# First down projection: eight output tiles in eight PSUM banks, and another order of its weight chunks

**Profile.** One profiled execution on the slowest core, in us unless ns is written; L12 is line 12 of the kernel. 1 busy time (PEld: TensorE's weight loads), 2 busy tenths in 40 slices (PEclk: granted clock), 3 DMA queues, 4 the chain that ended last, 5 costly groups with the idle time before them and its releaser, 6 DMA issues.

```text
span 438.0 us, 7481 instructions; the slowest of 8 cores (435.6 to 438.0 us)
## 1 busy us (share of the span) xinstructions
PE 425.2 (97%) x2814; PEld 349.7 (80%) x2814; DVE 278.3 (64%) x481; ACT 229.9 (52%) x421; POOL 36.4 (8%) x43
## 2 busy tenths in 40 slices
PE   4999999999999999999999999999999999999995
PEld 2778877768789899999999999999889985333663
DVE  2987866777766388999999884675837552211101
ACT  4754557657574477667666665544736542310201
POOL 1310401011010000000222000101100110000000
PEclk9999999999999999999999999999999999999999
DMA  7967136110163769999999989985899999999991
GB/s 178 271 217 243 56 102 171 49 48 1 51 200 100 276 211 315 332 342 330 330 327 343 316 238 250 337 287 187 260 328 320 341 350 307 342 342 345 305 344 46
DMA packets 34324, 106.64 MB, mean 243 GB/s; under 512 B 4016, under 2 KB 6320, under 8 KB 34288
## 3 DMA queue, kind: packets, MB, share of 16 engines
q1 hardware_dynamic: 33248, 104.69, 74.6%
q10 hardware_dynamic: 1040, 1.46, 1.1%
HBM read 105.88 MB, written 0.26 MB: 242 GB/s over the span
## 4 chain that ended last, share of the span: by engine, by line
PE 91%; DMA 2%; DVE 2%; SPq 2%; ACT 2%; issue 1%; DVEq 0%
PE ps L594 15%; PE ps L600 14%; PE ps L783 8%; PE ps L907 7%; PE ps L754 6%; PE ps L580 4%; PE ps L581 4%; PE ps L582 4%; PE ps L874 4%; PE ps L688 3%; PE ps L669 2%; DMA x_all<-in_xT 2%; PE ps L862 2%; PE ps L928 2%; PE ps L653 1%; PE ps L847 1%
## 5 line engine op out<-in xcount | busy, mean ns | idle before, releaser
L1359 DVE TENSOR_TENSOR w_lo<-w_raw,w_hi 128x512 fp32r<-128x512 f32 (+2 forms) x34 | 30.9, 912 | 14.6 <-ACT w_hi L1046 14.4
L594 PE MATMUL ps<-xb,wf_hi 128*128 128x368 f32 x200 | 38.6, 335 | 0.0
L594 PE MATMUL ps<-xb,w_hi 128*128 128x368 f32 x192 | 37.0, 335 | 0.0
L1359 DVE TENSOR_TENSOR w_lo<-w_early,w_hi 128x1024 fp32r<-128x1024 f32 x24 | 29.3, 1223 | 8.9 <-ACT w_hi L1046 8.8
L594 PEld LDWEIGHTS ps<-xb,wf_hi 128*128 128x128 f32 x200 | 32.7, 189 | 0.3 <-ACT vC L1046 0.2
L594 PEld LDWEIGHTS ps<-xb,w_hi 128*128 128x128 f32 x192 | 31.4, 189 | 0.2 <-issue 0.2
L1359 DVE TENSOR_TENSOR wf_lo<-w_early,wf_hi 128x1024 fp32r<-128x1024 f32 x22 | 26.7, 1218 | 4.6 <-ACT wf_hi L1046 4.5
L1046 ACT ACTIVATE w_hi<-w_early 128x1024 fp32r<-128x1024 f32 x24 | 25.1, 1051 | 6.1 <-PE ps L600 4.7
L1046 ACT ACTIVATE w_hi<-w_raw 128x512 fp32r<-128x512 f32 (+2 forms) x34 | 24.5, 724 | 6.2 <-DMA w_raw<-in_w_vB 3.7
L600 PE MATMUL ps<-xb,wf_lo 128*128 128x184 f32 x200 | 25.7, 271 | 0.0
L600 PEld LDWEIGHTS ps<-xb,wf_lo 128*128 128x128 f32 x200 | 25.7, 191 | 0.0
(11 more groups left out here) (324 smaller groups left out, 1071.1 us busy)
## 6 DMA issues: line engine op xcount, KB each, us to landing
w_early<-in_w_u SPq DMA_DIRECT2D x37, 512.0 KB, 18.0
w_early<-in_w_d SPq DMA_DIRECT2D x23, 512.0 KB, 13.7
w_raw<-in_w_u SPq DMA_DIRECT2D x19, 512.0 KB, 12.5
w_early<-in_w_c SPq DMA_DIRECT2D x12, 512.0 KB, 7.5
w_raw<-in_w_d SPq DMA_DIRECT2D x11, 512.0 KB, 15.2
w_late<-in_w_u SPq DMA_DIRECT2D x9, 512.0 KB, 16.2
w_raw<-in_w_B SPq DMA_DIRECT2D x16, 256.0 KB, 3.1
w_raw<-in_w_eo SPq DMA_DIRECT2D x8, 512.0 KB, 5.2
```

What stands on the lines that cost most here:

```text
L594: mm(halves(dst[:, 0:2 * W], W), tile(c, j)[0], pair, start=(k == 0), stop=False, skip_group_check=True)
L1359: return tt(out, full, high.bitcast(F32), sub)
```

**Old kernel.**

| what | value |
|---|---|
| time, median of 3 runs | 442.38 us (440.98 to 507.53) |
| the profiled execution's own time | 439.91 us |
| span of the profiled core | 438.0 us (all cores 435.6 to 438.0) |
| TensorE (PE) busy | 425.2 us, 97% |
| VectorE (DVE) busy | 278.3 us, 64% |
| ScalarE (ACT) busy | 229.9 us, 52% |
| GpSimd (POOL) busy | 36.4 us, 8% |
| DMA | 106.64 MB, mean 243 GB/s |
| share of PE in the chain that ended last | 91% |

**Computes.**

```python
def swiglu(h, w_gate, w_up, w_down):
    return (jax.nn.silu(h @ w_gate) * (h @ w_up)) @ w_down

def reference(x, ...):
    h = x
    for layer in range(DEPTH):                       # DEPTH = 2
        i = layer // 2
        if layer % 2 == 0:
            h = h + even_mixer(rmsnorm(h, ev_norm[i]), ...)
        else:
            h = h + odd_mixer(rmsnorm(h, od_norm[i]), ...)
        h = h + swiglu(rmsnorm(h, ffn_norm[layer]), ffn_w_gate[layer], ffn_w_up[layer], ffn_w_down[layer])
    return rmsnorm(h, final_norm)                    # D_FF = 2816
```

**Modification.** Output tiles 0 to 7 of `d0` take banks 0 to 7, each its own. The chunks come as 0 to 11, 13, 14, 16, 17, 19, 20, 12, 15, 18, 21, so the last ones read the deeper part of `h` only, and the part of `h` read last by each chunk is known (`hidden_used`). A place of `LATE` other than its first two opens as soon as the part of `h` under it was read for the last time, and `PLACE` is worked out anew with that. TensorE waits for the gate and up values of the last pair instead of the residual before it uses a bank; pairs of output tiles are complete at other positions (`DOWN_PAIR`), and pair 2's low parts are made ahead of the split of that slot.

```diff
@@ -86,6 +86,17 @@
 C0 = AT["c", 0]
 DEFERRED = 4
 KEPT = 4
+DOWN_ORDER = [*range(11), 11, 13, 14, 16, 17, 19, 20, 12, 15, 18, 21]
+DOWN_TILES = [[divmod(8 * c + j, FT) for j in range(8)] for c in DOWN_ORDER]
+DOWN_LAST = {m: [(k, i) for i, tiles in enumerate(DOWN_TILES) for n, k in tiles if n == m][-1][0] for m in range(KT)}
+DOWN_PAIR = {max(i for i, tiles in enumerate(DOWN_TILES) for m, _ in tiles if m // 2 == j): j for j in range(4)}
+
+
+def hidden_used(a, b):
+
+    return max((i for i, tiles in enumerate(DOWN_TILES) for _, k in tiles if (5 + k) * 2 * W > a and (4 + k) * 2 * W < b), default=FT - 1)
+
+
 OWN_ORDER = [0, 1, 4, 5, 2, 3, 6, 7]
 EARLY_TURNS = {AT["B", 7], *range(AT["B", 15] + 2, FIRST_TILE + NT)}
 HIGH_B = {AT["B", 4 * pair + 2 * n + 1] + later: (pair, n) for pair, n, later in (
@@ -133,6 +144,7 @@
 OPENS = {NEAR: -1, EARLY: AT["eo", 7] + 2, LATE: AT["d0", FT - 1] + 1, RING1: AT["c", 15] + 1, RING2: AT["c", 15] + 1,
          LAST: AT["c", 14] + 10, MIDDLE: AT["d0", 0] + 3, TOP: -1}
 RAW = CHUNKS_IN[NEAR] * 8 * P
+LATE_AFTER = [hidden_used(n * 8 * P, (n + 1) * 8 * P) for n in range(CHUNKS_IN[LATE])]
 
 
 def freed(c):
@@ -146,7 +158,7 @@
 
 def _places():
 
-    free = [(OPENS[region] + (2 if region == LATE and n < 2 else 0), region, n)
+    free = [((OPENS[region] + 2 if n < 2 else AT["d0", LATE_AFTER[n]] + 1) if region == LATE else OPENS[region], region, n)
             for region in CHUNKS_IN for n in range(CHUNKS_IN[region])]
     for c in range(max(EO0, U0 - CHUNKS_IN[NEAR]), U0):
         free[(c - EO0) % CHUNKS_IN[NEAR]] = (freed(c), NEAR, (c - EO0) % CHUNKS_IN[NEAR])
@@ -446,18 +458,13 @@
         def twice(ap):
             return ap.unsqueeze(1).to_broadcast([ap.shape[0], 2, ap.shape[1]])
 
-        def down_pair(i):
-
-            j = (8 * (i + 1)) // (2 * FT)
-            return j - 1 if j > (8 * i) // (2 * FT) else None
-
         def residual_groups(s):
 
             phase, i = past(s)
             if phase == "eo" and i == 7:
                 return [("f0", j, j) for j in range(4)]
-            if phase == "d0" and down_pair(i) is not None:
-                return [("od", down_pair(i), 4 + 2 * (down_pair(i) % 2))]
+            if phase == "d0" and i in DOWN_PAIR:
+                return [("od", DOWN_PAIR[i], 2 * DOWN_PAIR[i])]
             return []
 
         def feed_bank(i):
@@ -527,7 +534,7 @@
                     sp.wait_ge(o_act, 8)
                     sp.wait_ge(o_dve, 8)
                 if e is None and region == LATE:
-                    sp.wait_ge(chunk_used, after_chunk("d0", FT - 1))
+                    sp.wait_ge(chunk_used, after_chunk("d0", FT - 1 if PLACE[c][1] < 2 else LATE_AFTER[PLACE[c][1]]))
                     if PLACE[c][1] < 2:
                         sp.wait_ge(ss_done, SUM_AT["od"])
                 if e is None and region == MIDDLE:
@@ -538,6 +545,8 @@
                 if e is None and region == LAST:
                     sp.wait_ge(pv_done, 16)
                 phase, i = CHUNKS[c]
+                if phase == "d0":
+                    i = DOWN_ORDER[i]
                 if phase == "u1" and i < 8:
                     i = OWN_ORDER[i]
                 if phase == "cv":
@@ -896,17 +905,16 @@
                     last = chunk_low(c, steps)
                 elif phase == "d0":
                     pe.wait_ge(w_hi_ready, SPLIT_NO[c] + 1)
-                    for j in range(8):
-                        m, k = divmod(8 * i + j, FT)
+                    for j, (m, k) in enumerate(DOWN_TILES[i]):
                         if m == 0 and k % 2 == 0:
                             pe.wait_ge(h_done, k // 2 + 1)
                         if m == 0 and k == 0:
-                            pe.wait_ge(up_done, FP - 1)
-                        if k == 0 and m in (4, 6):
-                            pe.wait_ge(res_done, 4 + m // 2 - 1)
-                        mm(halves(ps[:, 4 + m % 4, 0:2 * W], W), tile(c, j)[0], h[:, k, :, :], start=(k == 0), stop=False,
+                            pe.wait_ge(gate_sum, FP)
+                        if k == 0 and m in (2, 4):
+                            pe.wait_ge(up_done, FP - 1 if m == 2 else FP)
+                        mm(halves(ps[:, m, 0:2 * W], W), tile(c, j)[0], h[:, k, :, :], start=(k == 0), stop=False,
                            skip_group_check=True)
-                    steps = [(ps[:, 4 + m % 4, :], h[:, k, :, :], k, FT) for m, k in (divmod(8 * i + j, FT) for j in range(8))]
+                    steps = [(ps[:, m, :], h[:, k, :, :], k, DOWN_LAST[m] + 1) for m, k in DOWN_TILES[i]]
                     last = chunk_low(c, steps)
                 elif phase == "cv":
                     pe.wait_ge(xb_low, KT + i + 1)
@@ -1448,7 +1456,7 @@
             def residual(name, j, bank):
                 n = ("f0", "od").index(name)
                 if n:
-                    dve.wait_ge(chunk_used, after_chunk("d0", (2 * FT * (j + 1) + 7) // 8 - 1))
+                    dve.wait_ge(chunk_used, after_chunk("d0", next(i for i, pair in DOWN_PAIR.items() if pair == j)))
                 else:
                     if j < 3:
                         dve.wait_ge(eo_done, j + 1)
@@ -1620,6 +1628,8 @@
                     minima(t)
                 if tile_at(s, 4) == NT - 1:
                     output_rows(NT // 3 - 1)
+                if ("od", 2, 4) in residual_groups(s - 1):
+                    residual_low("od", 2)
                 if not C0 <= s <= C0 + 19:
                     for c in SPLIT_AT.get(s, ()):
                         split(c)
@@ -1627,7 +1637,7 @@
                     if name == "od" and j < 3:
                         residual(name, j, bank)
                 for name, j, bank in residual_groups(s - 1):
-                    if name == "od" and j < 3:
+                    if name == "od" and j < 2:
                         residual_low(name, j)
                 for k in TILES_AT.get(s, ()):
                     dve.wait_ge(sq_act, k + 1)
```

**Predicted.** TensorE was taken to bound the kernel, busy throughout the first down projection. From 442.4 us, 0 to 0.5 us off for earlier loads and 0 to 0.5 us on for waits gave 442.2 us, range 439.6 to 444.4.

**Effect.** About level: a run takes 0.37% less time than it did.

| | before | changed |
|---|---|---|
| median of 21 runs each | 442.20 us | 440.81 us |
| lowest | 440.72 us | 439.62 us |
| the profiled execution's own time | 439.91 us | 440.47 us |
| span of the profiled core | 438.0 us | 438.7 us |

The ratio of the changed kernel to the one before is 0.9963, with an interval of 0.9946 to 0.998: about 1.6 us faster, small but clear of noise.

A forecast was written before the change was run, and what follows sets the result against it.

The forecast's parts named there:

- TensorE's work stays the same: Around the first down projection: TensorE keeps its 400 matmuls and their shapes, busy all 56.00 us, so nothing is taken off it.
- Five transfers can start up to 11 us earlier: Weights lying over the hidden tensor: five loads can start up to five chunks, 11 us, before 306.38 us.
- Nobody waits for what this brings, so it is worth 0 us, or 0.5 us where transfers run late: Last weights: TensorE is busy without a gap while they land, so earlier loads give 0 us, perhaps 0.5 us.
- VectorE gets the residual of tiles 4 and 5 too late, 0.8 us, and TensorE may wait 0 to 0.5 us: End of the first down projection: additions and low parts end at 306.8, up to 0.8 us late; TensorE waits 0 to 0.5 us.

The follow-up runs named there:

- run 2: Not a follow-up run: the words are only part of "Both kernels run 2,814 matmuls", a count for the kernel before and the changed one.

**Why the prediction was right in its range and wrong on what an early load is worth.**

The prediction gave 442.2 us within 439.6 to 444.4 and no change beyond 2%; measured were 440.81 us and a ratio of 0.9963 (0.9946 to 0.998). Its time came within range with two of its steps wrong, and the gain that it had at nothing or 0.5 us is clear of noise. Its own sum also gives 442.4 and not 442.2 us: 442.4 with 0 to 0.5 us off and 0 to 0.5 us on is 441.9 to 442.9 us.

*TensorE's work stays the same: held.* Both kernels run 2,814 matmuls. From the first matmul of the first down projection to the first of the second layer's up projection every core of both profiled executions took 114.3 to 114.4 us. The change of banks and order neither won nor cost TensorE anything there.

*Five transfers can start up to 11 us earlier: held, but for the count.* Four loads into places over the hidden tensor started before the projection ended, 38.5, 40.7, 43.0 and 47.5 us behind its first matmul; the fifth place that is read out early is one of the two that open later all the same. Before the change the first such load started at 49.7 us, and the DMA share in the 4 us from 302 us rose from 0.54 to 0.98.

*Nobody waits for what this brings, so it is worth 0 us, or 0.5 us where transfers run late: this step failed.* It read the slack of the last weights from one execution, and that one took 439.91 us while all 21 timed runs took 440.72 us or more. In usual runs TensorE waits at the very end of the kernel for the last weights of the last down projection. That is the main cause of the gain: the early loads let the chain of transfers end sooner, and these waits get shorter. It is shown from three sides, and the waits stand in traces: with the places opened as before but the new order and banks, six of the 8 cores wait 0.5 to 1.8 us for the last weights, and with the whole change five of 8 wait 0.3 to 1.2 us in one execution and none of the four cores looked at in another. With the early opening undone (and with it the new list of places), banks and order kept, the kernel took 443.06 us (ratio 1.0017), so the opening is worth 0.54% (1.0017 against 0.9963), 2.4 us, where the sum had 0 to 0.5 us. With 1 MB less to load per core at the very end and the matmuls as they were, the kernel before fell to a ratio of 0.9952 and the changed one to 0.9942, which can't be told apart: when the last weights are in time, no gain of the change can be seen. And with the same places opened 4.7 us later than before, the kernel took 448.06 us, 5.6 us more by its ratio of 1.0127, with the waits all for the last weights. The warning stood in the table of times: the profiled execution was 2.5 us under the median (442.38 - 439.91), and its last weights landed on average only 1 us ahead of the point from which TensorE would have waited.

*VectorE gets the residual of tiles 4 and 5 too late, 0.8 us, and TensorE may wait 0 to 0.5 us: this step failed too, in the other direction.* The addition was expected behind two splits that end near 303.9 us in the trace of the kernel before, 47.6 us behind the first matmul of the projection; it ran at 45.3 us, between the two (the second of them, 46.4 us before, came at 48.6 us). VectorE had room for that because the addition had left its old place at 38.6 us and the splits after it ran up to 2.2 us sooner. The last pair began 49.8 us behind the first matmul of the projection, against 49.7 us before, and TensorE was busy for all 4 us from 306 to 310 us. The term is 0. Its bound was also a little tight: the matmul at 310.99 us, where the prediction has TensorE want the low part of the weights, takes the high part, and the first that takes the low part starts at 311.34 us.

*Why the gain is 1.6 us and not the 5 us by which the early weights landed sooner.* One bound is how much TensorE waited at all: with 1 MB less to load at the very end, where no traced core waits any more, the kernel before ran only 2.1 us shorter and the changed one 2.6 us shorter than the kernel before with all its loads, and an earlier start of the loads can give back no more than these waits. The other is that the lead does not last. The next loads behind the early ones, the first of `u1`, wait for places that the value weights leave, and these come free 62.1 us behind the start of the projection in every kernel run here. The kernel before still had 4.2 loads in flight at that moment, the changed one 1.6; so the DMA engines, freed sooner, ran into a hole (share 0.88 and 260 GB/s at 310 to 324 us, where it was 1.01 and 324 GB/s). Further loads wait for places freed one by one. Against the kernel with banks and order alone the lead was 5.4 us, then 2.2 us at the load issued at 95 us, and 0.7 us at the last landing, in one execution of each. That this hole is where the lead goes is read from the traces. A run with a head start of 4.5 us instead of 11.2 us gave two times, 441.15 and 441.21 us, beside one of 440.47 us for the kernel before, and settles nothing.

*Open.* Banks and order alone were slower by 0.7 us at a ratio whose interval just misses 1 (1.0001 to 1.0033). That comes from five of its 11 times, in which the slowest core or two had a granted clock of 0.993 or 0.994; the other six average 442.15 us, the kernel before 442.17 us. In the kernel with the places opened 4.7 us later, the cores with a granted clock of 0.990 to 0.993 fell to half of it behind their waits for the last weights, so the same is likely here, but none of the five was traced. So part of the opening's 2.4 us may be clock that is not lost, as the changed kernel has no such core in 16 times; against the six times without one it is 1.5 us (442.15 - 440.63, the averages). Why banks and order alone should meet this more often than the kernel before, with one in 18, is not known: up to 102 us behind the first matmul of the projection its loads start within 0.3 us of those before, but for two that start 2.0 and 2.2 us sooner, its matmuls take as long, and its last weights landed 2.1 us later in the one profiled execution (175.2 against 173.1 us).

**What to carry to other kernels.**

A TensorE that is busy to the last in one trace does not prove that the stream of weights has slack: compare the profiled execution's own time with the median, and look how far the last landing lies ahead of its use on each core. If that distance is about as large as the scatter of the runs, idle DMA far ahead can cost time at the end, even where the transfer that starts late is wanted 40 us later: here a start 4.7 us later cost 5.6 us. The way back is not as wide: loads landed 5 us sooner gave 1.6 us. To size an earlier start, first find how long the end waits at all (leave out a part of the last loads and time that), then follow the queue to the next place that opens at a fixed moment: the traces here suggest that head start beyond the backlog at that point turns into a hole.

**What was not expected of the hardware.**

With the places opened later, the end was hit twice. TensorE's busy time fell to 1.11 of 2 us at 428 to 430 us and 0.37 of 1 us at 432 to 433 us, and then its granted clock fell from 1.00 to 0.50 (1.2 GHz) for the last 6 us of matmuls; these took 0.63 us each, those at full clock 0.38 us. On such a core the last `d1` matmul ended 4.6 us behind the last landing (185.35 - 180.77, core 0), and 2.4 us on the two cores that kept the clock. Six of the 8 cores lost it, and their granted clock over the whole span is 0.990 to 0.993, where the other two have 0.997 and 0.999. The slowest core that kept it took 444.5 us and the slowest of all 445.8 us, so about 1.3 us of the 5.6 us are this fall, and 4.3 us remain for a delay of 4.7 us (an estimate from these spans). The Trainium skill, "TensorE: Matmul & The Clock Gate", section "HAM oscillation — how this bites in real kernels", tells of a kernel whose clock goes back to half where short groups of matmuls alternate with waits for DMA. The trace agrees in that, with 1.00 and 0.50, and here no single wait on the profiled core was longer than 1.15 us.

With all 8 cores streaming, a core got 328 to 336 GB/s at 374 to 413 us in the profiled executions before and after, at a DMA share of about 1.00, and the average of the cores at 358 to 374 us was 318 GB/s before and 294 GB/s after. The Trainium skill, "HBM Reference", section "Specifications (TRN2)", puts a core's share at about 358 GB/s when both cores of a pair stream; the rates here lie under it by 6% or more.
